# Eight edits to the order of a gated attention and mLSTM layer: one more adaLN column on TensorE, gate sums in one row, angles and splits at new places

## The chip, the cores and the metric

One Trainium2 chip, 8 cores, one launch. Core c makes the output of token block c (128 tokens), and each core computes by itself what it needs of the blocks before it; the cores don't talk to each other. The metric is device microseconds of the slowest core.

## The reference, cut to what matters

```python
mod = silu(c) @ w_ada + b_ada                    # 3 x 1024 columns: shift, scale, gate
h = rmsnorm(x, norm_w) * (1 + scale) + shift
aq, ak, av, az, mq, mk, mv, mo, mz, mi, mf, ga, gm = split(h @ w_in)
aq, ak = rope(aq, positions), rope(ak, positions)        # cos and sin of positions * inv_freq
y_att = (sliding_window_attention(aq, ak, av, sinks) * silu(az)) @ w_att_branch
mq = silu(causal_conv(mq, conv_q)); mk = silu(causal_conv(mk, conv_k)) * 256 ** -0.5
hm = mlstm_chunkwise(mq, mk, mv, mi + b_i, log_sigmoid(mf + b_f))
hm = rmsnorm_per_head(hm) * m_norm_w * sigmoid(mo)
y_m = (hm * silu(mz)) @ w_m_branch
merged = sigmoid(ga) * y_att + sigmoid(gm) * y_m
out = rmsnorm(x + gate * (merged @ w_out), final_norm_w)
```

All is float32. D = 1024, 1024 tokens, 16 attention heads over 4 key heads, window 128, 4 mLSTM heads of 256.

## The kernel before, in words

Each engine runs one list of instructions that is written out by hand, and semaphores tie the lists together. An engine never passes over a waiting instruction, so the written order is the schedule.

**Splits.** A float32 product is made of three fast TensorE passes (L502 to L504): high part by high part and the two mixed products. So each weight unit (512 KB, 128x1024) is loaded into a slot of a ring, ScalarE copies its high part (`split_high`, L399), VectorE subtracts to get the low part (`split_low`, L405), and only then may TensorE use it. A weight chunk is 4 units; the chunks come in the order k0, mq0, mq1, k1, kv, aq0, aq1, az0, az1, mo0 and so on, and use the two halves of the ring in turn, so that a chunk's load waits for TensorE's last read of the chunk two before it. mq0 and mq1 are used unsplit (L595).

**adaLN.** Shift and scale come in 8 columns of 128 channels. For the columns in `TILED_MODS` TensorE makes the sums over the 1024 rows (`mod_sums`, L534), VectorE moves them out of PSUM (`move_rows`, L1345). For the others VectorE makes the sum in 9 instructions (`ada_sum`, L1356 to L1363). TensorE turns each into a column (`mod_columns`, L546), VectorE makes shift and scale of it (`mod_vectors`, L1377 to L1380), ScalarE applies them (L939), ScalarE and VectorE split h (L942, L1396). `SUMS_AFTER` and `MODS_AFTER` say after which (row tile, half, key tile) of the first key products the sums and columns stand in TensorE's list.

**Gate.** The third part of adaLN is summed by GpSimd: 8 tiles of 512 KB through two buffers, each with one product, three halving adds and one add into `gate_acc` (L1296 to L1302). SyncE loads tile n once tile n - 2 is done (`load_gate`, L430), in between its other loads, and waits there in order. `mask_own(h)` (L1289), one GpSimd add per mLSTM head, needs `m_bc` and serves the decays of head h.

**Row chain.** From the input and forget gates VectorE makes small row vectors (L1485 to L1536). TensorE's list has small products in it that wait for them: `row_o`, `row_t`, `row_m` (L771 to L781) between the query products (L595), then `g_col` and `m_bc`. Behind `row_m` stands `late_key_tile(4)`, the first product with chunk k1. VectorE's list there: row chain, `convolve_query(0)` and `(1)` (L1461, L1469), then `m_row`, `m_top`, `m_first` (L1519 to L1524) for `row_m`, then `split_low("k1", (0,))`.

**Keys and scores.** Each key tile is scaled by ScalarE (`key_in`), convolved by VectorE (`convolve_key`, L1451), passed through silu (`key_out`). Each pair of tiles gives a head's scores (`key_query`, L629), which VectorE multiplies with the decays (`decay_scores`, L1552). Then kv (own block and the block before), aq0, aq1, az0, az1; VectorE frees the banks of kv in `rope_keys`, and aq0 needs the bank of the own block. x itself is split too (`x_high`, `x_low`, L1543), one piece per token block, for the weighted sums of x (`weighted_x`), which stand behind az1.

**Angles.** `angles()` (L1567 to L1581) is 10 dependent VectorE instructions on 128x64 values, SBUF to SBUF. Their sine and cosine are needed by `rope_keys`.

Of the kernel before, what the change touches and what calls it, by code (L numbers as in the profile page):

```python
# [10 lines left out]
ALU = mybir.AluOpType  # L11
# [4 lines left out]
P = 128  # L16
D = 1024
S = 1024
KT = D // P
NB = S // P  # L20
OWN = NB - 1
HALF = 512
HD = 64
HEADS = 16
KVH = 4
MH = 4
# [15 lines left out]
TWO_PI = 6.283185307179586  # L42
PI_A = 6.25
# [17 lines left out]
SUMS_AFTER = {(0, 0, 0): 1, (0, 1, 0): 2, (2, 1, 2): 5}  # L61
MODS_AFTER = {(0, 0, 2): 1, (1, 0, 0): 2, (1, 1, 2): 3, (2, 1, 0): 4, (3, 0, 2): 5, (4, 1, 2): 6, (5, 1, 2): 7}
TILED_MODS = (0, 1, 2, 5)
# [103 lines left out]
def build(nc, x, weights, ada, ada_gate, vec_pack, row_pack, selectors, w_gates, positions, sinks, inv_freq, b_gate, final_w, out):  # L167
    with ExitStack() as ctx:
# [242 lines left out]
        def _(sp):  # L411
            def load(name, first=0, last=UNITS):
                for q in range(first, last):
                    s = slot_of(name, q)
                    before = earlier(name, q)[-1] if earlier(name, q) else None
                    if name == "mq0":
                        sp.wait_ge(mod_full, UNITS + q + 1)
                    elif name == "wo1":
                        sp.wait_ge(slot_free[slot_of("mv1", q)], token_use("mv1", q) + 1)
                    elif before is not None:  # L420
                        sp.wait_ge(slot_free[s], token_use(*before) + 1)
                    sp.dma_start(raw[s][:, :, :], weights[UNIT_ROW[name] + q]).then_inc(slot_loaded[s], 16)
# [7 lines left out]
            def load_gate(n):  # L430
                if n >= 2:
                    sp.wait_ge(gate_stepped, GATE_STEPS * (n - 1))
                sp.dma_start(gate_tile[n % 2][:, :, :], ada_gate[n]).then_inc(gate_loaded[n % 2], 16)
# [26 lines left out]
            for n in range(2, 6):  # L460
                load_gate(n)
            load("mq1")
            load_gate(6)
            load("k1")
            load("kv")
            load("aq0", 0, 1)
            load_gate(7)
            load("aq0", 1, 2)
# [437 lines left out]
        def _(act):  # L906
# [166 lines left out]
            split_high(act, "kv", (0,))  # L1073
            key_in(6)
            split_high(act, "kv", (1, 2, 3))
            for half in range(2):
                score_high(2, half)
            split_high(act, "aq0", (0, 1))
# [57 lines left out]
            release("nq", nq_copied, 1)  # L1136
            for n in range(2):
                b = BANKS["qt"][n]
                act.wait_ge(bank_full[b], FULL_USE["qt", b] + 1)
                act.activation(q_t[:, 4 * n:4 * n + 4, :].rearrange("p j c -> p (j c)"), bank(b), ACT.Copy).then_inc(qk_turned, 1)  # L1140
                act.wait_ge(qk_turned, n + 2)
                act.nop().then_inc(bank_free[b], 1)
            split_high(act, "az1")
# [111 lines left out]
        def _(pool):  # L1255
# [49 lines left out]
            for n in range(5):  # L1305
                gate_sums(n)
            mask_own(0)
            for n in range(5, KT):
                gate_sums(n)
            for h in range(1, MH):  # L1310
                mask_own(h)
# [26 lines left out]
        def _(dve):  # L1338
# [69 lines left out]
            ada_sum(3)  # L1408
# [62 lines left out]

            convolve_key(0)
# [44 lines left out]
            convolve_query(1)  # L1517
            full(dve, "row_t")
# [44 lines left out]
            def angles():  # L1563

                shape = [P, 2, HD // 2]
                dve.wait_ge(small_loaded, 16 * 4)
                dve.tensor_copy(pos_f[:, :], pos_i[:, :]).then_inc(angle_step, 1)  # L1567
                dve.wait_ge(angle_step, 1)
                dve.tensor_tensor(ang[:, :, :], pos_f[:, :, None].broadcast_to(shape), freq[:, None, :].broadcast_to(shape), ALU.mult).then_inc(angle_step, 1)
                dve.wait_ge(angle_step, 2)  # L1570
                dve.tensor_scalar(turns[:, :, :], ang[:, :, :], 1.0 / TWO_PI, None, ALU.mult).then_inc(angle_step, 1)
                dve.wait_ge(angle_step, 3)
                dve.tensor_copy(turns_i[:, :, :], turns[:, :, :]).then_inc(angle_step, 1)
                dve.wait_ge(angle_step, 4)
                dve.tensor_copy(turns[:, :, :], turns_i[:, :, :]).then_inc(angle_step, 1)
                for n, part in enumerate((PI_A, PI_B, PI_C1, PI_C2)):
                    dve.wait_ge(angle_step, 5 + n)
                    dve.scalar_tensor_tensor(out=ang[:, :, :], in0=turns[:, :, :], scalar=-part, in1=ang[:, :, :],
                                             op0=ALU.mult, op1=ALU.add).then_inc(angle_step, 1)
                dve.wait_ge(angle_step, 9)  # L1580
                dve.tensor_scalar(ang[:, :, :], ang[:, :, :], PI_TOP, -PI_TOP, ALU.min, ALU.max).then_inc(angle_step, 1)  # L1581

            split_low(dve, "k1", (2,))
            angles()
# [11 lines left out]
            split_low(dve, "kv", (0, 1, 2))  # L1596
# [3 lines left out]
            split_low(dve, "kv", (3,))  # L1600
            split_low(dve, "aq0", (0,))
# [34 lines left out]
            split_low(dve, "aq0", (1, 2))  # L1636
            rope_keys(0, "kvo", 2)
            split_low(dve, "aq0", (3,))
            for half in range(2):
                decay_scores(3, half)  # L1640
            split_low(dve, "aq1", (0,))
            x_low(0)
            split_low(dve, "aq1", (1,))
# [6 lines left out]
            x_low(1)  # L1650
# [61 lines left out]

            split_low(dve, "az1")
            for n in range(2, NB):
                x_low(n)
# [250 lines left out]
```

## Time and profile before

| | |
|---|---|
| median of 3 runs | 387.2 us (385.38 to 401.95) |
| the profiled execution's own time | 387.15 us |
| its span, slowest core (5) | 385.2 us |
| spans of the 8 cores | 379.1 to 385.2 us |
| busy in the span: TensorE, VectorE, ScalarE, GpSimd | 91%, 71%, 63%, 15% |

Time and span differ by 1.95 us, which lie outside the first and last instruction. The 401.95 us run is one in which a die ran slower.

### The profile page before, as it was taken

The page shows a single profiled execution, that of the slowest core. Times are in us where ns is not written, and L with a number is a line of the kernel's source. Part 1 is how long each engine was busy: PE and PEld are TensorE (multiplying, and loading weights), DVE is VectorE, ACT ScalarE, POOL GpSimd, SP SyncE. Part 2 cuts the span into 40 slices and gives each one's busy share as a digit, 9 for nine tenths or more (in the row PEclk, how much of TensorE's full clock was granted, in tenths as well). Part 3 has the DMA queues.
Part 4 walks back from the last instruction along what each step waited for, and adds up shares of the span by engine and source line. Part 5 has one row for each costly group of instructions (what it writes and reads, how often), then busy time and mean ns, then how long its engine had stood idle before and what let it go on. Part 6 is the DMA issues. An engine that isn't in the chain of part 4 may idle for free.

```text
span 385.2 us, 5085 instructions; the slowest of 8 cores (379.1 to 385.2 us)
## 1 busy us (share of the span) xinstructions
PE 351.5 (91%) x1862; PEld 293.3 (76%) x1862; DVE 274.0 (71%) x420; ACT 244.3 (63%) x363; POOL 59.2 (15%) x84
## 2 busy tenths in 40 slices
PE   0699899999789999999799879999999999999893
PEld 0587677778778888888678657878888888897682
DVE  0574969439639796489796798583768687788975
ACT  3665564543627829586873767786987785577742
POOL 3320000699301960000000000000000000010000
PEclk9969899999989999999899998999999999999999
DMA  7999972122895310556886645362376975599911
GB/s 220 318 336 339 271 275 85 56 82 83 250 301 215 109 40 16 140 167 203 269 305 225 201 144 182 134 191 90 105 269 195 309 282 196 177 333 294 353 47 54
DMA packets 28722, 75.70 MB, mean 197 GB/s; under 512 B 2965, under 2 KB 11157, under 8 KB 27674
## 3 DMA queue, kind: packets, MB, share of 16 engines
q1 hardware_dynamic: 28410, 74.85, 59.6%
q10 hardware_dynamic: 288, 0.52, 0.4%
q8 instruction: 15, 0.25, 0.3%
q14 instruction: 9, 0.07, 0.1%
HBM read 74.84 MB, written 0.52 MB: 196 GB/s over the span
## 4 chain that ended last, share of the span: by engine, by line
PE 45%; issue 23%; DVE 11%; POOL 8%; DMA 7%; ACT 6%; SPq 1%; POOLq 0%; DVEq 0%; ACTq 0%
PE pp L502 13%; PE pp L504 13%; PE pp L503 13%; DVE w_lo L405 4%; DMA x_in<-x 3%; POOL gate_tile L1300 3%; DMA raw<-weights 3%; POOL gate_tile L1296 2%; DVE x_lo L1543 2%; DVE keys L1451 2%; PE pp L629 2%; PE pp L662 2%; ACT w_hi L399 2%; ACT squares L920 1%; PE pp L652 1%
## 5 line engine op out<-in xcount | busy, mean ns | idle before, releaser
L405 DVE TENSOR_TENSOR w_lo<-raw,w_hi 128x1024 fp32r<-128x1024 f32 x84 | 99.8, 1227 | 27.0 <-ACT w_hi L399 25.3
L399 ACT ACTIVATE w_hi<-raw 128x1024 fp32r<-128x1024 f32 x84 | 83.9, 1051 | 7.2 <-DMA raw<-weights 5.9
L502 PE MATMUL pp<-ht_hi,w_hi 128*128 128x512 f32 x128 | 52.2, 408 | 0.9 <-DVE w_lo L405 0.3
L503 PE MATMUL pp<-ht_lo,w_hi 128*128 128x512 f32 x128 | 50.6, 395 | 0.0
L504 PE MATMUL pp<-ht_hi,w_lo 128*128 128x512 f32 x128 | 50.5, 394 | 0.0
L502 PE MATMUL pp<-w_hi,ho_hi 128*128 128x512 f32 x104 | 43.8, 422 | 5.8 <-DVE w_lo L405 3.8
L504 PE MATMUL pp<-w_hi,ho_lo 128*128 128x512 f32 x104 | 42.4, 408 | 0.0
L503 PE MATMUL pp<-w_lo,ho_hi 128*128 128x512 f32 x104 | 42.3, 406 | 0.0
L1451 DVE SCALAR_TENSOR_TENSOR keys<-pp,vec,keys 128x1021 f32<-128x1021 f32 (+2 forms) x24 | 30.8, 1282 | 0.9
L502 PEld LDWEIGHTS pp<-w_hi,ho_hi 128*128 128x128 f32 x104 | 20.3, 196 | 12.7 <-DVE w_lo L405 3.8
L502 PEld LDWEIGHTS pp<-ht_hi,w_hi 128*128 128x128 f32 x128 | 24.3, 190 | 7.3 <-issue 2.3
L504 PEld LDWEIGHTS pp<-ht_hi,w_lo 128*128 128x128 f32 x128 | 24.5, 191 | 5.4
L503 PEld LDWEIGHTS pp<-ht_lo,w_hi 128*128 128x128 f32 x128 | 24.4, 191 | 4.6
L502 PE MATMUL pp<-at_hi,x_hi 128*128 128x512 f32 x64 | 25.3, 395 | 0.0
L503 PE MATMUL pp<-at_lo,x_hi 128*128 128x512 f32 x64 | 24.9, 390 | 0.0
L504 PE MATMUL pp<-at_hi,x_lo 128*128 128x512 f32 x64 | 24.9, 390 | 0.0
L519 PE MATMUL pp<-vec,x_in 128*128 128x128 f32 x64 | 12.6, 384 | 13.3 <-DVE x_in L1367 13.3
L939 ACT ACTIVATE xt<-xt,shift,scale 128x512 f32<-128x512 f32 x16 | 12.9, 809 | 17.7 <-DVE scale L1380 17.7
L504 PEld LDWEIGHTS pp<-w_hi,ho_lo 128*128 128x128 f32 x104 | 20.3, 195 | 5.0
L503 PEld LDWEIGHTS pp<-w_lo,ho_hi 128*128 128x128 f32 x104 | 20.4, 196 | 4.7 <-issue 0.2
L519 PEld LDWEIGHTS pp<-vec,x_in 128*128 128x128 f32 x64 | 11.9, 209 | 13.7 <-issue 13.7
L1300 POOL TENSOR_TENSOR gate_tile<-gate_tile 128x512 f32<-128x512 f32 (+2 forms) x24 | 20.8, 866 | 1.9
(256 smaller groups left out, 699.8 us busy)
## 6 DMA issues: line engine op xcount, KB each, us to landing
raw<-weights SPq DMA_DIRECT2D x92, 512.0 KB, 5.4
ada_tile<-ada SPq DMA_DIRECT2D x8, 1024.0 KB, 13.6
x_in<-x SPq DMA_DIRECT2D x8, 512.0 KB, 11.6
gate_tile<-ada_gate SPq DMA_DIRECT2D x8, 512.0 KB, 4.1
x<-x SPq DMA_DIRECT2D x8, 512.0 KB, 6.7
aside_raw<-weights SPq DMA_DIRECT2D x8, 512.0 KB, 7.1
fin_w<-final_w SPq DMA_DIRECT2D x1, 512.0 KB, 10.0
res<-x SPq DMA_DIRECT2D x1, 512.0 KB, 11.0
```

The costliest lines, as they stand in the source:

```text
L399: act.activation(w_hi[s][:, :, :], raw[s][:, :, :], ACT.Copy).then_inc(hi_made, 1)
L405: dve.tensor_tensor(w_lo[s][:, :, :], raw[s][:, :, :], w_hi[s][:, :, :].bitcast(F32), ALU.subtract).then_inc(lo_made, 1)
L502: pe.matmul(o, lh, rh, start=first, stop=False)
L503: pe.matmul(o, lh, rl, start=False, stop=False)
L504: return pe.matmul(o, ll, rh, start=False, stop=last)
L519: ins = pe.transpose(bank(BANKS[f"xt{n}"][half])[:, j * P:(j + 1) * P], x_in[:, n, (4 * half + j) * P:(4 * half + j + 1) * P], ident)
L629: ins = pe.matmul(bank(BANKS[name][n // 4])[:, (n % 4) * P:(n % 4 + 1) * P], keys[:, h % 2, f, n * P:(n + 1) * P], query[:, 2 * h + f, :], ...
L662: ins = pe.matmul(bank(BANKS[name][0])[:, j * HD:(j + 1) * HD], prob_t[:, blk, j, :], v_tok[:, blk, i * HD:(i + 1) * HD], start=(blk == 0) ...
L939: act.activation(h, h, ACT.Identity, scale=scale[:, k:k + 1], bias=shift[:, k:k + 1]).then_inc(h_made, 1)
L1296: pool.tensor_tensor(tile[:, :, :], tile[:, :, :], silu_c[:, :, None].broadcast_to([P, KT, P]), ALU.mult).then_inc(gate_stepped, 1)
L1300: pool.tensor_tensor(tile[:, 0:rows, :], tile[:, 0:rows, :], tile[:, rows:2 * rows, :], ALU.add).then_inc(gate_stepped, 1)
L1451: dve.scalar_tensor_tensor(out=k[:, late:], in0=wide(f"key{c}")[:, 0:S - late], scalar=col(V_CK, 4 * c + j), in1=k[:, late:], op0=ALU.mult ...
```

## The change

It has these parts:
- column 3 of adaLN goes from VectorE's sum to TensorE's (`SUMS_AFTER`, `TILED_MODS`, `move_rows(3)` for `ada_sum(3)`);
- all eight gate sums stand in a row on GpSimd, and `mask_own(0)` behind them;
- SyncE issues mq1 ahead of gate tile 5, and gate tile 7 ahead of kv;
- `angles()` stands ahead of the wait for `row_t` on VectorE, not behind `split_low("k1", (2,))`;
- kv and aq0 are split in another order on ScalarE and VectorE; half of az1's high parts come ahead of the copies of q; `x_low` 0, 1 and 2 come earlier, and 3 to 5 ahead of az1's low parts, 6 and 7 behind them.

```diff
-SUMS_AFTER = {(0, 0, 0): 1, (0, 1, 0): 2, (2, 1, 2): 5}
+SUMS_AFTER = {(0, 0, 0): 1, (0, 1, 0): 2, (1, 0, 2): 3, (2, 1, 2): 5}
-TILED_MODS = (0, 1, 2, 5)
+TILED_MODS = (0, 1, 2, 3, 5)
@@ sync
-            for n in range(2, 6):
+            for n in range(2, 5):
                 load_gate(n)
             load("mq1")
+            load_gate(5)
             load_gate(6)
             load("k1")
+            load_gate(7)
             load("kv")
-            load("aq0", 0, 1)
-            load_gate(7)
-            load("aq0", 1, 2)
+            load("aq0", 0, 2)
@@ scalar
             key_out(5)
-            split_high(act, "kv", (0,))
+            split_high(act, "kv")
+            split_high(act, "aq0", (0,))
             key_in(6)
-            split_high(act, "kv", (1, 2, 3))
+            split_high(act, "aq0", (1,))
             for half in range(2):
                 score_high(2, half)
-            split_high(act, "aq0", (0, 1))
             x_high(0)
...
             release("nq", nq_copied, 1)
+            split_high(act, "az1", (0, 1))
             for n in range(2):
...
-            split_high(act, "az1")
+            split_high(act, "az1", (2, 3))
@@ gpsimd
-            for n in range(5):
+            for n in range(KT):
                 gate_sums(n)
-            mask_own(0)
-            for n in range(5, KT):
-                gate_sums(n)
-            for h in range(1, MH):
+            for h in range(MH):
                 mask_own(h)
@@ vector
-            ada_sum(3)
+            move_rows(3)
             h_low(2)
...
             convolve_query(0)
             convolve_query(1)
+            angles()
             full(dve, "row_t")
             dve.tensor_copy(m_row[:, :], bank(7)[0:1, 0:2 * ROWS]).then_inc(row_dve, 1)
...
             split_low(dve, "k1", (2,))
-            angles()
             for half in range(2):
                 decay_scores(0, half)
...
-            split_low(dve, "kv", (0, 1, 2))
+            split_low(dve, "kv")
+            split_low(dve, "aq0", (0,))
             for half in range(2):
                 decay_scores(2, half)
             convolve_key(6)
-            split_low(dve, "kv", (3,))
-            split_low(dve, "aq0", (0,))
+            split_low(dve, "aq0", (1,))
+            x_low(0)
             convolve_key(7)
...
             rope_keys(1, "kvp", 1)
-            split_low(dve, "aq0", (1, 2))
+            x_low(1)
             rope_keys(0, "kvo", 2)
-            split_low(dve, "aq0", (3,))
+            split_low(dve, "aq0", (2, 3))
             for half in range(2):
                 decay_scores(3, half)
-            split_low(dve, "aq1", (0,))
-            x_low(0)
-            split_low(dve, "aq1", (1,))
+            split_low(dve, "aq1", (0, 1))
...
             split_low(dve, "aq1", (3,))
-            x_low(1)
+            x_low(2)
...
+            for n in range(3, 6):
+                x_low(n)
             split_low(dve, "az1")
-            for n in range(2, NB):
+            for n in range(6, NB):
                 x_low(n)
```

## Rows read from the trace of the kernel before

**Rows 1.** The spans and clocks of the cores.
```profile
core 1: 384.5 us, clock 0.989
...
core 5: 385.2 us, clock 0.971
```
**Rows 2.** The waits of TensorE, core 5: total us, times, longest us.
```profile
PE pp L502 <- DVE w_lo L405: 5.2, 6, 2.4
PE pp L595 <- DMA raw<-weights: 3.1, 3, 1.4
```
**Rows 3.** Stretches of core 5: length, busy of PE, PEld, DVE, ACT, POOL, PEclk, DMA share.
```profile
233.30:236.70 3.40, 3.40 (x10) 2.63 (x9) 2.50 (x5) 1.86 (x4) 0.61 (x1) 0.51 0.48 135
115.00:186.00 71.00, 70.64 (x378) 60.44 (x378) 55.80 (x78) 50.91 (x83) 17.15 (x19) 1.00 0.44 139
```
**Rows 4.** Timeline of adaLN, core 5: start us, us, what, [idle before <-releaser].
```profile
44.10 0.61 PE L546 MATMUL pp<-ones,acc 128*128 128x1 f32 x4 [1.44 <-DVE acc L1363]
46.03 2.46 DVE L1359 SCALAR_TENSOR_TENSOR acc<-ada_tile,silu_c,acc 128x256 f32<-128x256 f32 x6
49.22 0.50 PE L546 MATMUL pp<-ones,acc 128*128 128x1 f32 x4
51.15 1.07 PE L534 MATMUL pp<-ada_tile,c_wide 128*32 128x256 f32 x16
```
**Rows 5.** Timeline of TensorE, core 5: query products of mq0, first product of k1.
```profile
94.27 7.37 PE L595 MATMUL pp<-h_own,raw 128*128 128x132 f32 x64
115.23 0.47 PE L502 MATMUL pp<-ht_hi,w_hi 128*128 128x512 f32 x1 [0.35 <-DVE w_lo L405]
```
**Rows 6.** Timeline of GpSimd, core 5, gate sums around its pause.
```profile
99.74 0.46 POOL L1302 TENSOR_TENSOR gate_acc<-gate_acc,gate_tile 128x128 f32<-128x128 f32 x1
124.10 0.46 POOL L1289 TENSOR_TENSOR dec<-m_bc,vec 128x128 f32<-128x128 f32 x1 [23.90 <-ACT m_bc L1047]
130.56 1.89 POOL L1296 TENSOR_TENSOR gate_tile<-gate_tile,silu_c 128x1024 f32<-128x1024 f32 x1
135.68 1.90 POOL L1296 TENSOR_TENSOR gate_tile<-gate_tile,silu_c 128x1024 f32<-128x1024 f32 x1
```
**Rows 7.** Timeline of VectorE, core 5: query convolution, row chain, angles, first scores.
```profile
105.48 1.91 DVE L1469 SCALAR_TENSOR_TENSOR query<-xq,vec,query 128x128 f32<-128x128 f32 x6
111.01 0.21 DVE L1519 COPY m_row<-pp 1x64 f32<-1x64 f32 x1 [3.61 <-PE pp L777]
129.62 0.41 DVE L1567 CAST pos_f<-pos_i 128x2 f32<-128x2 int32 x1
130.69 1.82 DVE L1573 CAST turns_i<-turns 128x64 int32<-128x64 f32 x1
133.91 3.74 DVE L1578 SCALAR_TENSOR_TENSOR ang<-turns,ang 128x64 f32<-128x64 f32 x4
138.91 0.68 DVE L1552 SCALAR_TENSOR_TENSOR at_f<-pp,dec 128x512 f32<-128x512 f32 x1
```
**Rows 8.** SyncE, core 5: issue of mq1, and all gate tiles' time to landing.
```profile
95.47 3.20 SPq L422 DMA_DIRECT2D raw<-weights  x4
...
DMA to landing us min/median/max: 3.2/4.1/11.3
```
**Rows 9.** Timeline of core 5 from kv to mo0.
```profile
187.86 0.50 PE L502 MATMUL pp<-w_hi,ho_hi 128*128 128x512 f32 x1 [2.00 <-DVEq L1633]
218.81 7.26 DVE L1543 SCALAR_TENSOR_TENSOR x_lo<-x,x_rstd,x_hi 128x1024 fp32r<-128x1024 f32 x6
232.01 0.50 PE L502 MATMUL pp<-w_hi,ho_hi 128*128 128x512 f32 x1 [2.40 <-DVE w_lo L405]
```
**Rows 10.** Timeline of core 1, and its TensorE waits on low parts.
```profile
98.06 0.45 POOL L1302 TENSOR_TENSOR gate_acc<-gate_acc,gate_tile 128x128 f32<-128x128 f32 x1
113.55 0.50 PE L502 MATMUL pp<-ht_hi,w_hi 128*128 128x512 f32 x1
PE pp L502 <- DVE w_lo L405: 6.9, 7, 2.4
```

More of the change, by code:

```diff
@@ L1470, in convolve_query, with angles @@
                                                  op0=ALU.mult, op1=ALU.add).then_inc(q_conv, 1)
+            def angles():
+                shape = [P, 2, HD // 2]
+                dve.wait_ge(small_loaded, 16 * 4)
+                dve.tensor_copy(pos_f[:, :], pos_i[:, :]).then_inc(angle_step, 1)
+                dve.wait_ge(angle_step, 1)
+                dve.tensor_tensor(ang[:, :, :], pos_f[:, :, None].broadcast_to(shape), freq[:, None, :].broadcast_to(shape), ALU.mult).then_inc(angle_step, 1)
+                dve.wait_ge(angle_step, 2)
+                dve.tensor_scalar(turns[:, :, :], ang[:, :, :], 1.0 / TWO_PI, None, ALU.mult).then_inc(angle_step, 1)
+                dve.wait_ge(angle_step, 3)
+                dve.tensor_copy(turns_i[:, :, :], turns[:, :, :]).then_inc(angle_step, 1)
+                dve.wait_ge(angle_step, 4)
+                dve.tensor_copy(turns[:, :, :], turns_i[:, :, :]).then_inc(angle_step, 1)
+                for n, part in enumerate((PI_A, PI_B, PI_C1, PI_C2)):
+                    dve.wait_ge(angle_step, 5 + n)
+                    dve.scalar_tensor_tensor(out=ang[:, :, :], in0=turns[:, :, :], scalar=-part, in1=ang[:, :, :],
+                                             op0=ALU.mult, op1=ALU.add).then_inc(angle_step, 1)
+                dve.wait_ge(angle_step, 9)
+                dve.tensor_scalar(ang[:, :, :], ang[:, :, :], PI_TOP, -PI_TOP, ALU.min, ALU.max).then_inc(angle_step, 1)
             convolve_key(0)
@@ L1561, in score_low @@
                 dve.tensor_tensor(at_lo[:, n, t], at_f[:, n, t], at_hi[:, n, t].bitcast(F32), ALU.subtract).then_inc(at_ready, 1)
[L1563 to L1581, printed above, removed]
             split_low(dve, "k1", (2,))
-            angles()
             for half in range(2):
```

## The prediction

> **What bounds the kernel now.** I read the spans first: core 5 ends last, core 1 0.7 us before it [rows 1]. The profiled execution took 387.15 us, 1.95 more than its span, and the median shown is 387.2, so sums on the span carry over as they stand. Then TensorE, busy for 91% of the span: from 115 to 186 us it stands idle for less than 0.4 us in 71 [rows 3], so what delays it ahead of that delays the end. Its waits come next. After the start they are few, and all are short: on VectorE's adaLN sum, 1.44 us [rows 4]; on the loads of mq1, 3.1 us in all [rows 2]; on the bank that VectorE frees behind kv, 2.00 us [rows 9]; on low parts of weights, 5.2 us in all, of which 2.40 on mo0 [rows 2, 9]. Last the clock: behind some waits it falls to 1.2 GHz, as from 233.3 to 236.7, just after the 2.40 us wait; 3.4 us at half speed cost 1.7 us [rows 3]. Every edit aims at one of these waits. I go through them in order of time, first on core 5.
>
> **Column 3 by TensorE.** Removed: nine VectorE instructions, about 3.5 us (six of them 2.46 [rows 4]). Added: one sum on TensorE, 1.07 us, and one copy out of PSUM. The column product began at 44.10 after 1.44 us of waiting [rows 4], so the sum fills the place of the wait: the product begins at 44.10 - 1.44 + 1.07 = 43.7 and ends at 44.2. But column 4 is still VectorE's: some 0.4 us for the vectors of column 3, then 3.5 us of sum, and column 4's product starts at 48.2 where it started at 49.22 [rows 4]. What is late next is thus the next VectorE sum, and the gain is **1.0 us** (0.9 on core 1, by the same sum), not 1.44 and not the lost clock behind it. Later columns move along.
>
> **mq1 ahead of gate tile 5.** Now mq1 is issued from 95.47 [rows 8], because SyncE waits ahead of it for the fourth gate sum. After the change each unit goes as key tile 3 leaves its slot, the last at 94.1, the first some 4 us sooner, and into a quieter stretch of the queue. The 3.1 us of waits go. Gate tile 5 is issued when the fourth sum ends, as now. With no waits the two blocks of query products, 7.37 us each [rows 5], and 0.6 us of small products end at 94.27 + 15.3 = 109.6. Less the 1.0 from above TensorE is ready for k1 at 108.6; it began k1 at 115.23 [rows 5].
>
> **All gate sums in a row, and angles sooner.** This is where I see a loss. Now GpSimd ends its fifth sum at 99.74 + 0.46 = 100.2 and then pauses for 23.9 us [rows 6]. In just that pause VectorE runs the row chain, both query convolutions and `m_row`. After the change GpSimd goes straight on. A gate tile takes 5.12 us (135.68 - 130.56 [rows 6]) in five instructions, so three tiles take it from 100.2 to 115.6; tile 7 is issued behind k1 in the queue and adds a few tenths (gate tiles land 3.2 to 11.3 us after issue [rows 8]).
>
> What GpSimd does to VectorE the old place of the angles shows. There ten small instructions took from 129.62 to 138.91, 9.3 us. The cast that started at 130.69 ended at 132.51, and GpSimd's product, started at 130.56, ended at 132.45: VectorE waited for GpSimd's instruction, then ran. The four SCALAR_TENSOR_TENSORs (STT) on 128x64 took 0.94 us each; the convolution's, twice as wide and with GpSimd at rest, 1.91 / 6 = 0.32 [rows 6, 7]. So while GpSimd sums, an instruction of this kind gets through about once per GpSimd instruction. `at_f`, which reads PSUM, took 0.68 us beside the same sums [rows 7]: it isn't held.
>
> From 102.0 on VectorE has 24 such instructions in a row: two of the row chain, the 12 STTs of two convolutions (SBUF in, SBUF out, as the STTs of the angles), ten of the angles. GpSimd offers it 15 ends of instructions up to 115.7. One each: all but nine are through by 115.7, and these follow at about 0.23 each (my estimate, from the 0.32 of the twice as wide ones): the angles end at 117.9. If the convolutions' independent pairs pass two at an end, seven angles meet GpSimd and three follow: 116.7. I take 117.9, as the angles' rows show them one by one.
>
> Behind the angles stand `m_row` to `m_first`, 0.73 us, for which TensorE's `row_m` product waits, and then the low part of k1, 1.23 us, for the first k1 product. TensorE's list can't pass either. So k1 begins at 117.9 + 2.0 - 1.0 = 118.9 on core 5: 10.3 us of idle TensorE where there were 3.5 in all. The idle time ends at the lower clock: +1.7 as in [rows 3], at most twice that. **Stage: 118.9 + 1.7 - 115.23 = +5.4 us.** On core 1 the fifth sum ends at 98.51, 1.7 sooner, and k1 began at 113.55 [rows 10]: 117.9 - 1.7 + 2.0 - 0.9 + 1.7 - 113.55 = +5.5.
>
> The Trainium skill, SBUF — State Buffer, section "Who interferes with whom", has it that GpSimd and VectorE share a port pair which whoever issues first holds for its whole instruction, against VectorE instructions with two SBUF inputs or in a two-port mode; by it the convolutions are held too and the angles end at 117.9. By the trace alone, if only the angles were held and the convolutions ended at 107.4 as now [rows 7], the angles would need their 9.3 us and end at 116.7 at the latest, since GpSimd is done by 115.7: the rule moves the sum by 1.2 us. No row of this trace has a convolution beside a gate sum.
>
> The angles' old place gains 9.3 us of VectorE time, but TensorE didn't wait there [rows 3], so the 9.3 us are worth only what they hand to the next part. `mask_own(0)` behind all sums costs nothing: it waits for `m_bc` until 124.1 [rows 6], 8 us after the sums end, and k1 moves that later.
>
> **kv, aq0, az1 and x.** The four kv units and the first of aq0 go into the time in which VectorE waits for key 6; VectorE then has the bank of kv's own block free about 2 us before TensorE wants it (my reading: 183.9 against 185.9). So the 2.00 us wait goes, with the clock behind it, about 1.7. `x_low` costs 7.26 / 6 = 1.21 us each [rows 9]. Six of them stood between az1 and mo0; now three are behind aq0's and aq1's steps, three more stand ahead of az1, in idle time of VectorE, and two remain. That takes 4.8 us out of the chain that kept TensorE waiting for mo0, 2.40 the longest [rows 9], with 1.7 of clock behind [rows 3]. Of the 5.2 us of waits on low parts [rows 2] 0.35 belong to k1 [rows 5] and 1.1 to a late chunk at 357 us; the other 3.8, at aq1, az1 and mo0, should go. Moved past: ScalarE's copies of q now stand behind two az1 splits, 2.0 us, which run while TensorE multiplies az0; the 1.1 us wait for the copies stays as it is. Should az1 land late, these copies are late next, by up to 2 us. **Stage: -(2.0 + 3.8) - 2 x 1.7 = -9.2 us on core 5.** Core 1 loses no clock there; its waits on low parts are 6.9 [rows 10], of which 1.1 lie at 357 us and 0.4 are kept: -5.4 - 2.0 = -7.4.
>
> **Sum.** Core 5: 385.2 + 5.4 - 9.2 = 381.4. Core 1: 384.5 + 5.5 - 7.4 = 382.6, and it ends last. With 1.95 outside the span: **384.6 us**, 0.7% under the median. Beyond 237 us TensorE's chain is untouched and moves along. For this likeliest case 382.5 to 387: 1.2 less from the pairs and a little of rounding, and up to 2.4 more if the clock stays low twice as long or az1's splits come late.
>
> **Rivals.** (A) VectorE isn't held, or wins the port, and GpSimd waits: then the convolutions end at 107.4, the angles at 2.3 us more, k1 begins on core 5 at 107.4 + 2.3 + 2.0 - 1.0 = 110.7; stage -2.8, end 373.2. Core 1: -2.6, end 374.5, **376.4 us**. For it: independent STTs in pairs, back to back, stand nowhere beside gate sums in this trace, and whoever is first wins. Against: all ten angles were held, and `turns_i` for GpSimd's whole instruction. (B) Slower: VectorE gets nothing through until GpSimd is done, in place of one instruction per end. GpSimd ends at 115.9; then 12 x 0.32, 0.7 for the masks, 0.5 of the row chain and 2.3 of angles end at 123.2, k1 begins at 124.2 on core 5, the stage is +10.7, and core 1 ends at 384.5 + 10.8 - 7.4 = 387.9, **389.9 us**; with the clock low for twice as long 391.6. It decides once fewer than about five instructions pass in the 15 ends: then the loss eats the 7.4 us of the later gain. For it: the masks and the row chain also ask for the port. Against: the angles passed at one per end. (C) That mq1's sooner issue doesn't show, as loads wait for slots, changes little, since k1 waits for VectorE by then.
>
> **How the numbers follow.** Forecast 0.65, A 0.2, B 0.13, others 0.02. The range goes from A's 376.4 to a little over B's, 376.5 to 390.5. A measurement here tells about 2%, 7.7 us, from no change: below 379.5 lies A and a mixed case, 0.22; above 394.9 only B with more mishaps, 0.04; the rest is 0.74.
>
> **What would show it.** No wait of L595 on loads; GpSimd without its pause at 100 us; convolution STTs (L1469) and angles well over 0.32 and 0.23 us each; a TensorE wait of 8 to 11 us ahead of the first k1 product with `m_first` and `w_lo` behind it, at the lower clock after; no waits at aq0 and mo0. Wrong if that TensorE wait is 2 to 3 us (A), or if the waits at aq0 or mo0 are still there.

## The result, and the profile after

The changed kernel took 401.52 us (median of four executions, 400.28 to 401.75) where the kernel before took 386.62 (385.38 to 401.95): a ratio of 1.04, interval 1.034 to 1.046. The forecast was 384.6 us, the range 376.5 to 390.5. In each of the changed kernel's four executions two or four cores had a mean granted clock of 0.91 (six in a fifth execution, 402.56 us, which the median leaves out) and the others 0.97 to 0.98. In the profiled one that is a long stretch at 0.81. So two stories have to be told apart: the schedule, read on cores without that stretch, and the clock.

The spans and clocks of the cores in the profiled execution (401.49 us), against [rows 1]:

```profile
core 0: 399.6 us, clock 0.910
core 1: 398.9 us, clock 0.912
core 2: 383.9 us, clock 0.978
...
core 4: 383.2 us, clock 0.977
core 5: 383.3 us, clock 0.978
```

Six cores end at 383.2 to 383.9 us, sooner than the slowest core before (385.2). Two end 15 us later, and they make the time. But of the six only core 5 gained. Cores 2, 3, 4, 6 and 7 end 1.2 to 4.1 us later than the same cores did before, for instance core 4, here with its first k1 product, before and after:

```profile
core 4: 379.1 us, clock 0.985
109.13 0.47 PE L502 MATMUL pp<-ht_hi,w_hi 128*128 128x512 f32 x1 [0.86 <-DVE w_lo L405]
```

```profile
118.69 0.77 PE L502 MATMUL pp<-ht_hi,w_hi 128*128 128x512 f32 x1 [0.95 <-DVE w_lo L405]
```

**The schedule, on core 5.** The waits of TensorE (total, times, longest), against [rows 2]:

```profile
PE pp L781 <- DVE m_first L1543: 11.5, 1, 11.5
PE pp L502 <- DVE w_lo L405: 3.2, 4, 1.1
PE pp L641 <- ACTq L1143: 1.1, 1, 1.1
PE pp L546 <- DVE acc L1361: 1.0, 1, 1.0
```

L595's waits on loads are gone, so is the wait on VectorE's release of the bank; L502's waits on low parts fell from 5.2 to 3.2 us. One wait of 11.5 us is new. TensorE around it on core 5, against [rows 5]:

```profile
102.00 3.87 PE L595 MATMUL pp<-h_own,raw 128*128 128x132 f32 x32
117.33 0.18 PE L781 MATMUL pp<-ones,m_first 1*4 1x1 f32 x2 [11.46 <-DVE m_first L1543]
118.46 0.76 PE L502 MATMUL pp<-ht_hi,w_hi 128*128 128x512 f32 x1 [0.95 <-DVE w_lo L405]
```

What holds VectorE up is seen beside it. GpSimd, against [rows 6]:

```profile
96.10 0.46 POOL L1303 TENSOR_TENSOR gate_acc<-gate_acc,gate_tile 128x128 f32<-128x128 f32 x1
101.56 1.90 POOL L1297 TENSOR_TENSOR gate_tile<-gate_tile,silu_c 128x1024 f32<-128x1024 f32 x1 [5.00 <-DMA gate_tile<-ada_gate]
106.63 1.94 POOL L1297 TENSOR_TENSOR gate_tile<-gate_tile,silu_c 128x1024 f32<-128x1024 f32 x1
112.45 1.90 POOL L1297 TENSOR_TENSOR gate_tile<-gate_tile,silu_c 128x1024 f32<-128x1024 f32 x1 [0.66 <-DMA gate_tile<-ada_gate]
117.09 1.54 POOL L1303 TENSOR_TENSOR gate_acc<-gate_acc,gate_tile 128x128 f32<-128x128 f32 x1
```

VectorE in the same stretch, against [rows 7]:

```profile
99.60 1.92 DVE L1467 SCALAR_TENSOR_TENSOR query<-xq,vec,query 128x128 f32<-128x128 f32 x6
101.43 2.05 DVE L1459 TENSOR_SCALAR xq<-xq,vec 128x3 f32<-128x3 f32 x2
103.52 6.55 DVE L1467 SCALAR_TENSOR_TENSOR query<-xq,vec,query 128x128 f32<-128x128 f32 x6
112.11 3.66 DVE L1485 SCALAR_TENSOR_TENSOR ang<-turns,ang 128x64 f32<-128x64 f32 x4
117.03 0.15 DVE L1543 SCALAR_TENSOR_TENSOR m_first<-m_row,m_top 1x4 f32<-1x4 f32 x1
```

GpSimd stands idle for 5.00 us because gate tile 5 lands late. The first convolution falls into that pause: 0.32 us for one SCALAR_TENSOR_TENSOR (STT), as before. The second meets the gate sums: 1.09 us each. The angles' STTs take 0.92 us each, near the 0.94 of their old place. Core 5 is an exception in this: on the other seven cores the first convolution is held too (4.6 to 6.6 us for its six STTs), and more of the angles run behind the sums. SyncE's list shows why the tile is late, against [rows 8]:

```profile
86.72 4.19 SPq L422 DMA_DIRECT2D raw<-weights  x4
91.46 5.46 SPq L433 DMA_DIRECT2D gate_tile<-ada_gate  x2
```

Tile 5 is issued at 91.46, the moment the fourth sum ends, but now with mq1's four units just ahead of it, and lands at 101.56.

**The clock.** The page's row of TensorE's granted clock in 40 slices, in tenths, first of core 0 (slices of 10.0 us), then of core 5 (9.6 us):

```profile
PEclk9999999999856888888888888899999999999998
```

```profile
PEclk9999999999975999999999999999999999999998
```

Between its start and its end core 5 has a low clock only around the wait, as 1.2 GHz (0.50, from 110.7 to 124.4 us); on core 0 it stays at 0.81, between 1.2 and 2.4 GHz, up to about 257 us. Stretches of core 0, then of core 2, which is on the same die (length, busy of PE, PEld, DVE, ACT, POOL, clock, DMA share, GB/s):

```profile
124.00:180.00 56.00, 56.00 (x266) 48.48 (x265) 27.99 (x32) 34.92 (x57) 1.40 (x3) 0.81 0.21 61
180.00:256.00 76.00, 74.98 (x321) 63.06 (x320) 62.13 (x81) 50.92 (x68) 1.08 (x2) 0.81 0.70 207
```

```profile
124.00:180.00 56.00, 56.00 (x299) 47.92 (x298) 35.41 (x40) 38.38 (x62) 1.86 (x4) 1.00 0.24 67
180.00:256.00 76.00, 73.74 (x372) 60.19 (x371) 63.25 (x84) 56.89 (x83) 1.23 (x2) 1.00 0.74 227
```

In these 132 us core 2 ran 671 matmuls and core 0 587. The 84 that are missing, at core 2's pace of 132 / 671 = 0.197 us, are 16.5 us; the spans differ by 15.7. So the 0.81 stretch is the whole difference between 384 and 400, as far as counts of matmuls tell it, since a few records can be missing. By the clock records it began at 96.7 us, 10.5 us before core 0 came to the wait (107.25): it does not come out of the wait.

Single executions 2 to 8% longer than their neighbours, with cores of one die at a lower clock, came to the kernel before and to six others too (for the kernel before 401.95 us once in 4 here, 407.8 once in 27 on the second chip); the medians below include them, the ratios with an interval leave them out.

### The profile page after: what moved, and what is told of

Same layout as the page of the kernel before. It is cut to its first block, busy times and chain, and to the rows that moved or that the text cites. A ratio compares the mean times of both kernels' runs of the same rounds, so it can differ in the third digit from the quotient of the medians.

```text
span 399.6 us, 5110 instructions; the slowest of 8 cores (383.2 to 399.6 us)
## 1 busy us (share of the span) xinstructions
PE 364.4 (91%) x1878; PEld 304.9 (76%) x1878; DVE 275.0 (69%) x412; ACT 244.9 (61%) x363; POOL 58.1 (15%) x84
## 4 chain that ended last, share of the span: by engine, by line
PE 73%; issue 9%; DVE 8%; DMA 4%; ACT 3%; POOL 0%; SPq 0%; POOLq 0%; DVEq 0%; ACTq 0%
PE pp L502 19%; PE pp L503 18%; PE pp L504 18%; PE pp L629 4%; DVE query L1467 3%; DMA x_in<-x 2%; DMA raw<-weights 2%; PE pp L595 2%; PE pp L662 2%; ACT squares L920 2%; PE pp L534 1%; DVE acc L1357 1%; PE pp L641 1%; PE pp L748 1%; PE pp L749 1%
## 5 line engine op out<-in xcount | busy, mean ns | idle before, releaser
L399 ACT ACTIVATE w_hi<-raw 128x1024 fp32r<-128x1024 f32 x84 | 84.3, 1052 | 10.5 <-DMA raw<-weights 8.8
L502 PE MATMUL pp<-ht_hi,w_hi 128*128 128x512 f32 x128 | 55.3, 432 | 1.4 <-DVE w_lo L405 1.0
L503 PE MATMUL pp<-ht_lo,w_hi 128*128 128x512 f32 x128 | 53.5, 418 | 0.0
L504 PE MATMUL pp<-ht_hi,w_lo 128*128 128x512 f32 x128 | 53.3, 417 | 0.0
L502 PE MATMUL pp<-w_hi,ho_hi 128*128 128x512 f32 x104 | 44.3, 426 | 0.0
L503 PE MATMUL pp<-w_lo,ho_hi 128*128 128x512 f32 x104 | 43.1, 414 | 0.0
L502 PEld LDWEIGHTS pp<-ht_hi,w_hi 128*128 128x128 f32 x128 | 26.4, 206 | 8.6 <-issue 3.3
L504 PEld LDWEIGHTS pp<-ht_hi,w_lo 128*128 128x128 f32 x128 | 26.4, 206 | 5.8
L503 PEld LDWEIGHTS pp<-ht_lo,w_hi 128*128 128x128 f32 x128 | 26.5, 207 | 4.9
L502 PE MATMUL pp<-at_hi,x_hi 128*128 128x512 f32 x64 | 25.8, 403 | 0.0
L502 PEld LDWEIGHTS pp<-w_hi,ho_hi 128*128 128x128 f32 x104 | 21.1, 203 | 5.3 <-issue 1.0
L939 ACT ACTIVATE xt<-xt,shift,scale 128x512 f32<-128x512 f32 x16 | 12.9, 809 | 15.3 <-DVE scale L1378 15.2
L953 ACT ACTIVATE keys<-pp,vec 128x1024 f32<-128x1024 f32 x8 | 8.8, 1116 | 21.4 <-PE pp L504 19.8
L519 PE MATMUL pp<-vec,x_in 128*128 128x128 f32 x64 | 10.4, 319 | 12.2 <-DVE x_in L1365 12.1
L1571 DVE SCALAR_TENSOR_TENSOR at_f<-pp,dec 128x512 f32<-128x512 f32 x8 | 5.5, 691 | 22.3 <-PE pp L629 22.0
## 6 DMA issues: line engine op xcount, KB each, us to landing
x_in<-x SPq DMA_DIRECT2D x8, 512.0 KB, 10.1
```

Source lines behind the costliest of these rows:

```text
L399: act.activation(w_hi[s][:, :, :], raw[s][:, :, :], ACT.Copy).then_inc(hi_made, 1)
L502: pe.matmul(o, lh, rh, start=first, stop=False)
L503: pe.matmul(o, lh, rl, start=False, stop=False)
L504: return pe.matmul(o, ll, rh, start=False, stop=last)
L519: ins = pe.transpose(bank(BANKS[f"xt{n}"][half])[:, j * P:(j + 1) * P], x_in[:, n, (4 * half + j) * P:(4 * half + j + 1) * P], ident)
L939: act.activation(h, h, ACT.Identity, scale=scale[:, k:k + 1], bias=shift[:, k:k + 1]).then_inc(h_made, 1)
```

## The experiments

They ran on four other chips, each set beside the kernel before on its own chip. Where a chip's two dies differ in clock the text says which cores are compared.

**again: the changed kernel as it is, second chip.** No edit.

> The changed kernel once more, nothing edited. Theory P (port): cores that keep the full clock between 95 and 256 us end at 383 to 385 us, with a TensorE wait of 10 to 12 us ahead of the first k1 product. For the granted clock of 0.81 that two cores show from 95 to 256 us there are two theories. Theory C (the change brings it): again every execution has at least two cores at 0.81, about 16 us later than the rest, and takes 400 to 402 us, while the kernel before takes 385 to 387 beside it. Theory L (it is drawn by lot, whatever the kernel): some executions take 385 to 386 us, or the kernel before shows about as many long ones.

389.81 us (12 executions, 389.1 to 390.55) beside 387.55: ratio 1.0053, interval 1.003 to 1.0077. The wait ahead of k1 is there on core 5 (11.36 us, k1 begins at 119.90), and no core's mean clock is under 0.95 in any of the 12 (0.91 on cores 0 and 1 above). Nor is 0.81 absent: by the clock records of the profiled execution each core has 26 to 45 us of it, in pieces of up to 15.1 us. So the stall belongs to the kernel; the 160 us do not come with it everywhere. Nor does the forecast gain: by medians the eight cores took 381.4 to 383.9 us of span in the kernel before and 385.7 to 386.6 here.

**gates_back: the gate sums around `mask_own(0)`, as before; all else changed.**

```diff
-            load_gate(7)
             load("kv")
-            load("aq0", 0, 2)
+            load("aq0", 0, 1)
+            load_gate(7)
+            load("aq0", 1, 2)
...
-            for n in range(KT):
+            for n in range(5):
                 gate_sums(n)
-            for h in range(MH):
+            mask_own(0)
+            for n in range(5, KT):
+                gate_sums(n)
+            for h in range(1, MH):
                 mask_own(h)
```

> The changed kernel with the gate sums as before: GpSimd pauses after five tiles until m_bc is there, tile 7 is loaded behind the first unit of aq0; the angles stay at their new place. Theory P: convolutions back to 0.32 us an instruction, angles about 2.5 us, the TensorE wait ahead of k1 falls from 11 us to 1 to 3, and cores at full clock end at 372 to 376. Rival (the angles alone hold TensorE up): the wait stays above 6 us. Theory C with the stop of all cores as its cause: no core at 0.81, 375 to 378 us in all. Theory C with something earlier as its cause (column 3, mq1): two cores at 0.81 still, 390 to 393 us. Theory L: some of each.

376.59 us, ratio 0.9711, interval 0.967 to 0.975. VectorE of core 5 at the place that [rows 7] showed:

```profile
100.36 1.91 DVE L1471 SCALAR_TENSOR_TENSOR query<-xq,vec,query 128x128 f32<-128x128 f32 x6
...
102.57 1.92 DVE L1471 SCALAR_TENSOR_TENSOR query<-xq,vec,query 128x128 f32<-128x128 f32 x6
...
105.55 1.00 DVE L1489 SCALAR_TENSOR_TENSOR ang<-turns,ang 128x64 f32<-128x64 f32 x4
...
107.27 0.15 DVE L1547 SCALAR_TENSOR_TENSOR m_first<-m_row,m_top 1x4 f32<-1x4 f32 x1
```

Both convolutions run at 0.32 us an STT and the angles' STTs at 0.25 where they had 0.92. TensorE waits 0.38 us for `m_first` and begins k1 at 108.70, 11.2 us before `again`. The gate sums in a row, with the place of tile 7's load that goes with them, thus cost 3.5% on this chip (1.0053 / 0.9711), and the rest of the change is worth 2.9%.

**ada_back: column 3 by VectorE again.**

```diff
-SUMS_AFTER = {(0, 0, 0): 1, (0, 1, 0): 2, (1, 0, 2): 3, (2, 1, 2): 5}
+SUMS_AFTER = {(0, 0, 0): 1, (0, 1, 0): 2, (2, 1, 2): 5}
-TILED_MODS = (0, 1, 2, 3, 5)
+TILED_MODS = (0, 1, 2, 5)
...
-            move_rows(3)
+            ada_sum(3)
```

> The changed kernel with column 3 summed by VectorE as before; all else as changed. Theory P: the wait ahead of k1 stays 10 to 12 us; TensorE waits 1.4 us at column 3 and 1.2 at column 4 again, and cores at full clock end about 1 us later, 384 to 386. Theory C with column 3 as its cause: no core at 0.81, 386 to 388 us. Theory C with another cause: 400 to 403 us. Theory L: some of each.

391.56 us, ratio 1.0094, 1.0067 to 1.0121, 0.4% over `again` with overlapping intervals. TensorE waits for VectorE's sums 2.7 us on core 5, not 1.0; the stall is 11.7 us. The waits show what column 3 is worth; in the time, 1.75 us between the medians, the gain is not clear of the noise.

**angles_back: the angles at their old place.**

```diff
             convolve_query(1)
-            angles()
...
             split_low(dve, "k1", (2,))
+            angles()
```

> The changed kernel with the angles at their old place, behind the third low part of k1; gate sums still in a row. Theory P: the second convolution is still held, some 8.6 us, but the ten instructions of the angles are out of the way: the wait ahead of k1 falls from 11 us to 4 to 6, the angles take 2.5 us at their old place as GpSimd is done by then, and cores at full clock end at 377 to 380. Rival (the convolutions would be held instead): the wait stays at 9 to 11. For the clock: with the stop as cause the 0.81 is gone or rarer, 379 to 382 us in all; with an earlier cause 394 to 397.

385.97 us, ratio 0.996, 0.993 to 0.999. The stall is 6.8 us on core 5, where 4 to 6 were expected: with ten instructions fewer in the line VectorE is through sooner, but both convolutions are held, 5.27 us and 3.95 us for six STTs. That is 3.8 us under `again`: with the gate sums in a row, moving the angles ahead is a loss.

**again_2: the changed kernel on a third chip.** No edit.

> The changed kernel as it is, a third look. P (the shared port alone: the change loses at the stall what it gains later): within 1% of the kernel before, 384 to 391 us, with no core whose granted clock stays at 0.81 from about 96 to 256 us. C (the change brings the long 0.81 stretch): 399 to 402 us, with two or more cores at 0.81 for about 160 us, as in the five executions first measured. L (the stretch belongs to the chip or the hour): either, and the kernel before shows it too where it shows here.

398.9 us beside 393.0. On this chip cores 4 to 7 were at 0.81 for 101 to 135 us in pieces in all four kernels profiled here. On cores 0 to 3 the slowest core took 388.7 us (median of six executions) where the kernel before took 384.2 (of seven). In pieces of at most 22.6 us, the 0.81 of the profiled execution adds up to 132 us on its worst core, and no stretch is as long as on the first chip; but the changed kernel is behind on the die with the higher clock as well.

**fine: GpSimd's gate sums in smaller pieces, same work.**

```diff
-                pool.tensor_tensor(tile[:, :, :], tile[:, :, :], silu_c[:, :, None]...).then_inc(gate_stepped, 1)
+                for k in range(0, KT, 2):
+                    ins = pool.tensor_tensor(tile[:, k:k + 2, :], tile[:, k:k + 2, :], ...)
+                ins.then_inc(gate_stepped, 1)
...
+                    for k in range(0, rows, min(rows, 2)):
+                        e = k + min(rows, 2)
+                        ins = pool.tensor_tensor(tile[:, k:e, :], tile[:, k:e, :], tile[:, rows + k:rows + e, :], ALU.add)
```

> The changed kernel with GpSimd's gate sums in smaller pieces: the product in four of two row tiles each, the first halving add in two; 8 or 9 instructions a tile instead of 5, the same work. P (VectorE gets through about once per end of a GpSimd instruction): more ends, so the second convolution and the angles get through in little more than half the time; the TensorE wait ahead of k1 falls from 11.4 us to 5 to 8 and the kernel is 3 to 6 us faster than the changed one, 383 to 387. Rival D (VectorE's loss is GpSimd's total time on the port, however it is cut): the wait stays at 10 to 12 us, the STTs of the second convolution still take 6.5 us in all, and the time stays at 389 to 391.

395.81 us, 3.1 under `again_2` in the same set. VectorE, core 5, and the end of GpSimd's pause for tile 5:

```profile
103.22 1.91 DVE L1472 SCALAR_TENSOR_TENSOR query<-xq,vec,query 128x128 f32<-128x128 f32 x6
...
105.43 3.63 DVE L1472 SCALAR_TENSOR_TENSOR query<-xq,vec,query 128x128 f32<-128x128 f32 x6
...
111.67 2.28 DVE L1490 SCALAR_TENSOR_TENSOR ang<-turns,ang 128x64 f32<-128x64 f32 x4
...
115.22 0.15 DVE L1548 SCALAR_TENSOR_TENSOR m_first<-m_row,m_top 1x4 f32<-1x4 f32 x1
```

```profile
105.51 2.61 POOL L1298 TENSOR_TENSOR gate_tile<-gate_tile,silu_c 128x256 f32<-128x256 f32 x4 [3.62 <-DMA gate_tile<-ada_gate]
```

GpSimd needs more time for a tile now (2.33 + 2.79 + 0.46 and small gaps make 5.7 us, not 5.12), yet the held STTs take 0.60 and 0.57 us where those of `again_2`'s two convolutions took 0.98 and 0.93. That is about one GpSimd instruction for each STT: 5.7 us in nine are 0.63 us each, 5.12 in five 1.02. VectorE's loss is set by how many GpSimd instructions end, not by how long GpSimd works. This is the step of the prediction that was least certain, and it stands.

The wait falls from 9.8 to 4.5 us on core 5 (10.4 to 7.2 on core 0), but not by this alone. The slower sums bring GpSimd's pause later, over the first convolution: it took 1.91 us here and 5.87 in `again_2`, which is 4.0 of the 5.3 us on core 5.

**orders_only: the kernel before with the new order of the kv, aq0, az1 and x splits alone.** The edit is the scalar part of the diff and the split and `x_low` lines of its vector part.

> The kernel before with the new order of the kv, aq0, az1 and x splits alone. By the prediction's sum the waits at aq0 (2.0 us) and mo0 (2.4) go with the clock behind them, 7.4 to 9.2 us off the spans: 378 to 381 us beside 387.5. Rival E (the gain of this part is given back by what is late next): 384 to 387 us, with waits on w_lo or the copies of q in other places between 180 and 240 us.

389.37 us beside 393.0; on cores 0 to 3, 378.5 beside 384.2, so 5.7 us. Core 0's waits between 180 and 240 us, next to `mq1_only` with the old order on the same chip: 1.1 us on the copies of q and 0.83 on a low part are left; there, 2.0, 1.46, 1.11, 0.39, 0.56, 2.39 and 0.82 stand. The waits went as forecast, and the gain fell short by 1.7 to 3.5 us. On cores 4 to 7, which spend longer at 0.81, it is 3.7 us (387.4 beside 391.1), and on the whole kernel 0.9%, about what rival E had at best (384 beside 387.5).

**mq1_only: the kernel before with mq1 loaded ahead of gate tile 5 alone.**

```diff
-            for n in range(2, 6):
+            for n in range(2, 5):
                 load_gate(n)
             load("mq1")
+            load_gate(5)
             load_gate(6)
```

> The kernel before with mq1 loaded ahead of gate tile 5 alone; the gate sums stay split around mask_own(0). By the prediction the waits of the mq1 products on loads (3.1 us) go and k1 begins 3 to 4 us sooner, as its convolutions are done by 107.4 us: 383 to 385 us. Rival F (VectorE's row chain and convolutions are late next, so the wait only moves ahead of k1): k1 begins at the same time within 1 us, and 386 to 388 us.

392.46 us beside 393.0; on cores 0 to 3, 382.0 beside 384.2. No wait of the query products is left, and k1 begins at 109.0 us on cores 0 and 5, with no wait ahead of it, where `orders_only` on the same chip begins it at 110.6 and 110.3. So 1.3 to 1.6 us at k1 on these two cores (over all eight, with one profile each, from 2.1 us later to 4.0 sooner) and some 2 us of the span on cores 0 to 3, where 3 to 4 were expected. The whole kernel gained 0.5 us, as little as rival F had it.

**before_2: the kernel before, on a fourth chip, for its trace.** No edit.

> The kernel before as it is, for its trace beside the next three. L (the 0.81 level belongs to the chip): its stretches at 0.81 are there too, at the places where the changed kernels show them on this chip. M (a TensorE that runs on without a pause asks for it): the first stretch, near 95 to 110 us, is absent or under 6 us, since the waits on mq1 stand in it, where the kernels with mq1 loaded early had 11 to 20 us. Time as the kernel before, 386 to 393 us by the chip.

391.01 us. The granted clock of its core 5 in 40 slices of 9.7 us:

```profile
PEclk9999899999899999989899998999998899988998
```

The kernel before has 0.81 too: by the clock records 77 to 92 us on cores 4 to 7, the first piece of 15.1 us on core 5 at 95 to 110 us; on cores 0 to 3 it has 11 to 20, the first piece 6.9. So M's "under 6 us" missed.

**mq1_back: the changed kernel with mq1 behind gate tile 5.** The edit of `mq1_only` taken back in the changed kernel.

> The changed kernel with mq1 loaded behind gate tile 5 again; gate sums in a row and all else as changed. The waits of L595 on loads (about 3 us) return and the wait ahead of k1 shortens by as much, since VectorE sets when k1 may begin: k1 begins within 1 us of where it did. L: 0 to 1 us from the changed kernel. M: the 0.81 stretch ahead of k1 falls from 14 to 20 us to under 8, which gives back 1 to 2 us.

390.46 us beside 390.79, and this one missed. The query products' waits on loads came back only in part (1.7 us on core 0, 0.4 on core 5), and k1 did not begin at 118 to 121 us: it began at 113.2 and 113.4 on these cores, after a wait of 3.1 and 3.2 us for `m_first`. M's first piece at 0.81 is under 8 us on cores 0 to 3 (6.1 to 6.7) and 15.1 on the others. The order of the two loads, not only that of the sums, makes the stall.

**gates_back_2: gates_back on the fourth chip.** Its edit is above.

> The changed kernel with the gate sums split around mask_own(0) as before, a second time, on this chip. P: no long wait ahead of k1, 0.97 to 0.98 of the kernel before, whatever the chip's level of clock. M: where the chip asks for 0.81, this kernel, which leaves TensorE no pause, shows longer stretches of it than the kernel before, and part of the gain is lost: 0.98 to 0.99.

384.35 us beside 390.79, a ratio of medians of 0.983, a little over what P had. On cores 0 to 3, 374.8 beside 384.0, 2.4%. Time at 0.81: 32 to 40 us on cores 0 to 3 (before: 11 to 20), 91 to 92 on the others (77 to 92).

**best: gates_back with column 4 summed by TensorE too.**

```diff
-SUMS_AFTER = {(0, 0, 0): 1, (0, 1, 0): 2, (1, 0, 2): 3, (2, 1, 2): 5}
+SUMS_AFTER = {(0, 0, 0): 1, (0, 1, 0): 2, (1, 0, 2): 3, (2, 0, 0): 4, (2, 1, 2): 5}
-TILED_MODS = (0, 1, 2, 3, 5)
+TILED_MODS = (0, 1, 2, 3, 4, 5)
...
-            ada_sum(4)
+            move_rows(4)
```

> The kernel of gates_back with the sum of adaLN column 4 on TensorE too, behind the first half of k-row 2. The wait of 1.04 us at column 4 is gone and VectorE's sum of column 6 starts sooner: 0.5 to 1.5 us under gates_back. Rival: the 1.07 us of the sum is not hidden, as no wait is left in that place to fill, and it is the same as gates_back within 0.5 us.

383.65 us, 0.7 under gates_back_2 by the medians, while the fastest executions are alike (382.8 and 382.74). The wait at column 4 is gone. A gain in time can't be told from nothing here.

**again_3, mq1_back_2, gates_back_3: three kernels side by side on a fifth chip.** Edits as above.

> The changed kernel, beside mq1_back on one chip. P with the late gate tile: the wait ahead of k1 is 10 to 11.5 us, GpSimd stands idle 4 to 6 us for gate tile 5, and the time is 1 to 2% over the kernel before. L: an execution with pairs of cores at 0.81 for over 100 us comes only where this chip gives it to the other kernels too. C: it comes in most executions of this kernel and in none of the others.

> The changed kernel with mq1 behind gate tile 5. P with the late gate tile: GpSimd is not idle at gate tile 5, ends its sums about 5 us sooner, and k1 begins at 113 to 114 us where the changed kernel begins it at 118 to 121; 5 to 8 us faster than the changed kernel. Rival Q (the 3 us wait seen once was this chip's loads, not the order): the wait ahead of k1 is back at 8 us or more.

> The changed kernel with the gate sums split around mask_own(0), on this chip too. P: 2 to 3% under the kernel before, 3 to 4% under the changed one. C: with no stall no long stretch at 0.81. M: it shows at least as much time at 0.81 as the changed kernel, as TensorE has no pause.

Beside 391.26 us: 395.87 (ratio 1.013, 1.0066 to 1.0195), 390.79 (0.9999, 0.997 to 1.003) and 384.0 (0.984, 0.978 to 0.989, where 2 to 3% were expected). GpSimd of mq1_back_2, core 5:

```profile
97.19 2.01 POOL L1296 TENSOR_TENSOR gate_tile<-gate_tile,silu_c 128x1024 f32<-128x1024 f32 x1
...
105.65 1.90 POOL L1296 TENSOR_TENSOR gate_tile<-gate_tile,silu_c 128x1024 f32<-128x1024 f32 x1 [3.23 <-DMA gate_tile<-ada_gate]
...
113.59 2.26 POOL L1296 TENSOR_TENSOR gate_tile<-gate_tile,silu_c 128x1024 f32<-128x1024 f32 x1 [2.83 <-DMA gate_tile<-ada_gate]
```

Tile 5 is there when the fifth sum ends; tiles 6 and 7 come late instead. The first convolution falls into the pause for tile 6 (2.02 us for its six STTs), the angles' STTs into the one for tile 7 (1.00 us for four). The wait ahead of k1 is 4.3 us where `again_3` has 10.1, and k1 begins at 114.2, not 120.7. The sums do not end 5 us sooner, as was expected: they end at 119.1 us here and at 117.7 in `again_3`. On this chip all three kernels have 58 to 109 us at 0.81 on a core (again_3 74 to 106, mq1_back_2 58 to 107, gates_back_3 67 to 109), none of them 160 us at a stretch.

## Why the prediction was wrong, point by point

**Column 3: right.** What is late next is VectorE's sum of column 4, 1.05 us (forecast: a gain of 1.0 and a wait there). Column 4's product began 0.4 to 2.0 us sooner on seven cores, and 3.7 on core 5 (45.48 against 49.22), which had been the latest of the eight at that point before. ada_back has 2.7 us of such waits on core 5, not 1.0.

**mq1 earlier: right, with a price that was not seen.** The waits went. But "Gate tile 5 is issued when the fourth sum ends, as now" stopped at the issue: behind mq1's four units the tile took 10.1 us to land, near the upper end of the landings in [rows 8]. GpSimd stood idle 5.0 us for it and ended its sums at 118.6 us, not at 115.6 to 115.9. again_3 and mq1_back_2 show what the order of these loads is worth on one chip: k1 6.5 us later on core 5, 4.4 on core 0 (119.10 and 114.66). The difference is not when the sums end but where GpSimd pauses: on core 5 of again_3 ahead of the convolutions (97.5 to 100.9 us), in mq1_back_2 beside them and the angles (102.4 to 105.7 and 110.8 to 113.6).

**Gate sums in a row: right in mechanism, k1's time in part by luck.** k1 was to begin at 118.9 us on core 5 after 10.3 us of idle TensorE; it began at 118.46 after 11.46 + 0.95, as TensorE was ready at 105.9 us and not at 108.6. The path there had two misses that cancelled: GpSimd was later by the tile, and the first convolution fell into its pause and was not held. On the other seven cores it was held, and k1 began between 118.67 and 119.69. One instruction at a GpSimd end is borne out by `fine`; rival B (nothing gets through) by no run; gates_back, in which the two engines don't meet, took 376.59 us where rival A had 376.4, but on another chip and for another reason than A's. The Trainium skill, SBUF — State Buffer, section "Who interferes with whom", has VectorE and GpSimd take turns on one port pair for a whole instruction each: the trace agrees, 1.09 us for an STT beside gate sums, 0.32 without.

**kv, aq0, az1 and x: right in sign, too large by a little.** On core 5 a sum of 9.2 us was forecast. From the first k1 product to TensorE's end the kernel before took 378.64 - 115.23 = 263.4 us and the changed one 376.59 - 118.46 = 258.1, and of that the half clock behind the stall took 2.7 (thirteen steps from one matmul to the next, 5.69 us from 118.46 on, where 0.23 us each make 3.0): 8.0 us. Short by 0.82, a wait on a low part of mo1 that core 5 did not have before, and 0.34 at aq0 that stayed.

**The sum, where only the schedule counts.** Core 5 was to end at 381.4 and ended at 383.3: 1.2 of the 1.9 us are the last point, 1.0 the half clock (2.7, not 1.7, though inside "at most twice that"), and k1 0.4 sooner. Six of eight cores lie within 1.3 us of the 382.6 that the forecast named for the slowest. Had all eight run so, the time would have been about 386, next to no gain.

**Where the sum was started: not seen.** The forecast added up cores 5 and 1, the last to end before. They were also the latest at k1, 115.23 and 113.55 us; the other six began it at 109.1 to 112.0, so a k1 at 118.9 costs them more. By the forecast's own terms core 6, for instance, would end at 382.5 + (118.9 + 1.7 - 111.06) - 7.4 = 384.6, later than core 1's 382.6; it ended at 383.9 where it had ended at 382.5. So the forecast gain of 0.7% came from two late cores, not from all. `again` agrees on a second chip, with all eight cores later by their medians and the slowest by 0.5%, though its 26 to 45 us at 0.81 are in that too.

**The step that failed by most is the clock.** "The idle time ends at the lower clock: +1.7" is the only clock term that the forecast gave to the stage, and it tied the clock to idle time. In the executions first measured the term that counted was 16 us, on two to six cores, at a third level, 0.81, of which [rows 3] shows nothing: there the clock is 1.00 or 0.51. No rival had it, so 390.5 was the end of the range.

What brings it? That the changed kernel always does (C) fell: it ran 22 times on three further chips, none of the three profiles there has such a stretch, and the ratio is 1.005 to 1.015 (the last by the medians alone). That it is the chip alone (L) explains most: the kernel before has 77 to 92 us at 0.81 on one die of the fourth chip, and all kernels run there show it at much the same places. And the kernel before took 401.95 us in one of its four executions on the first chip, of which no trace was kept.

M, that TensorE asks for it by running without a pause, has one row for it: on cores 0 to 3 of the fourth chip the kernel before had 11 to 20 us, three kernels that spare TensorE waits 32 to 40. Against it stand the first piece in `before_2`, cores 6 and 7 there with 92 us in `before_2` and in `gates_back_2` alike, and the fifth chip, where gates_back_3 without the stall has as much of it as again_3 with it (67 to 109 and 74 to 106 us). So whether part of the gain is paid back in clock is open; gates_back's 2.9% on the second chip and 1.6 to 1.7% on the fourth and fifth, where 0.81 lasts longer, would fit.

The Trainium skill, TensorE: Matmul & The Clock Gate, section "Seeing it yourself", tells of a peak-current limiter that takes a whole die to 13/16 of the clock once three of its cores run dense matmuls, and holds it while the load lasts. 13/16 is the 0.812 of the clock records. That it takes a die and stays does not agree: cores 0 and 1 had 147 and 151 us of it, cores 2 and 3 beside them none, and on the other four chips it came in pieces of 2.3 to 38.4 us in the midst of work. By that rule alone the kernel before should have had it on the first chip too, where [rows 1] shows clocks of 0.989 and 0.971. What made the first chip give it to pairs of cores in each execution of the changed kernel, and in the profiled one of the kernel before not at all, was not settled: that chip did not come up again.

## What to carry to other kernels

Before two engines' lists are brought side by side, count the ends of the slower engine's instructions, not its busy time: where VectorE and GpSimd share SBUF, VectorE gets about one instruction through at each, so a row of long GpSimd instructions belongs where VectorE's results are not awaited, or is to be cut small. A load that is moved ahead of another delays the other's landing, even where its issue stays: follow it to who waits for it. Work out a sum for every core and not only for the last of one execution: what the others have at the same point decides whether they become the last. And measure on more than one chip: gates_back gained 2.9% on one and 1.6 to 1.7% on two others.

## What the runs showed of the hardware

- A granted clock of 0.81 on every core of the four other chips, in pieces of which 255 of 577 lasted 15.0 to 15.2 us and the longest 38.4 (mq1_only, core 4), and for 133.7 and 134.8 us without a break on cores 0 and 1 of the first. Cores 0 and 1, 2 and 3, 4 and 5, 6 and 7 show nearly the same pieces.
- GpSimd's gate tile in nine instructions took 5.7 us where five took 5.12, and a held STT of VectorE 0.60 us (fine) where it took 0.93 to 1.09 (again_2, after).
- A 512 KB gate tile landed 10.1 us after its issue behind four weight units.
